# Two output projections computed in fp32r parts, and the branch products reordered by branch

### What does this kernel compute?

```python
# first block, mixer: three branches, each with its own output matrix and gate
y_a = h @ w_a_out            # gated memory (mLSTM), 512 wide
y_b = u @ w_b_out            # convolution, 512 wide
y_c = o @ w_c_out            # attention, 512 wide
merged = sigmoid(g_a) * y_a + sigmoid(g_b) * y_b + sigmoid(g_c) * y_c   # 256 x 1024
x = x + merged @ w_out                                                  # "wo", 1024 x 1024
# then a mixture of 16 experts

# second block, mixer
o = jnp.concatenate([oA, oB], axis=-1)                 # 256 x 1024
return jnp.einsum('bte,ed->btd', o, w_out)             # "wp", 1024 x 1024
# then a mixture of 64 experts with routing, and the final norm
```

### Which lines change?

`wo` and `wp` are computed in three fp32r products. The weights and the factors (`merged`, `oT2`) are each split into high (ScalarE copy) and low (VectorE subtraction). The branch products run by branch in the order attention, convolution, memory, with the transposes of the memory output between the first two; the pieces of `y` are packed by branch, so that there are six instead of eight. Half gate projections `g30`, `g31`, `g32` are dealt out between the attention and the memory heads. `wo` starts when its first quarter of `merged` is split. The explicit load of ScalarE's logarithm and exponential table behind the gates is dropped.

```diff
-N_MIX1, MIX1_SLOTS = 59, 9
+N_MIX1, MIX1_SLOTS = 57, 9
...
-            def project(name, src):
+            def project(name, high, low, w_high, factor):
                 outs = [(t, n, fill(f"{name}{t}{n}")) for t in range(TT) for n in range(2)]
                 for q in range(4):
-                    w = cols(piece(f"{name}{q}"), 0, 2, 1024)
+                    piece(f"{name}{q}")
+                    wh, wl = (cols(v, 0, 2, 1024) for v in (w_high[q], ring_r[slot_of(len(order) - 1)].ap()))
+                    pe.wait_ge(sem("w_rest"), split_weights(f"{name}{q}"))
+                    pe.wait_ge(sem("factor_low"), split_factor(factor(q)))
                     for t, n, ps in outs:
                         for kk in range(2):
                             k = 2 * q + kk
-                            last = pe.matmul(ps, src[:, k, t * P:(t + 1) * P],
-                                             w[:, kk, n * 512:(n + 1) * 512],
-                                             start=(k == 0), stop=(k == KD - 1))
+                            for i, (x, v) in enumerate(((high, wh), (low, wh), (high, wl))):
+                                last = pe.matmul(ps, x[:, k, t * P:(t + 1) * P], v[:, kk, n * 512:(n + 1) * 512],
+                                                 start=(k == 0 and i == 0), stop=(k == KD - 1 and i == 2))
...
+            half_of("g30", 0)
             pe.wait_ge(sem("gate_rows"), 1)
...
-                if h in (1, 2):
-                    half_of("g30", h - 1)
                 if h:
+                    half_of(("g30", "g31", "g31")[h - 1], h % 2)
                     memory(h - 1)
-            feature_major("g31")
+            half_of("g32", 0)
             memory(AH - 1)
-            feature_major("g32")
-            pe.wait_ge(sem("memory_normed"), 1)
-            for t in range(TT):
-                turn(f"memT{t}", [(h_t[:, t, h, :], P) for h in range(AH)])
...
+            half_of("g32", 1)
+            def branch(i, src):
+                for j in range(4):
+                    whole = piece(f"y{i}{j // 2}") if j % 2 == 0 else ring[slot_of(len(order) - 1)].ap()
...
+            pe.wait_ge(sem("oT_ready"), 4)
+            branch(2, oT)
+            pe.wait_ge(sem("memory_normed"), 1)
+            for t in range(TT):
+                turn(f"memT{t}", [(h_t[:, t, h, :], P) for h in range(AH)])
+            pe.wait_ge(sem("conv_out"), 1)
+            branch(1, uc)
+            pe.wait_ge(sem("memT_ready"), 2)
+            branch(0, hT)
+            project("wo", merged_high, merged_low, [wo_high[q % 2] for q in range(4)], lambda q: f"merged{q}")
...
-            act.preload_act_table_set("natural_log_exp_and_others")
+            for q in range(2):
+                weights_high(f"wo{q}", wo_high[q])
+            for j in range(4):
+                act.wait_ge(sem("merged_ready"), j + 1)
+                act.activation(merged_high[:, 2 * j:2 * j + 2, :], merged[:, 2 * j:2 * j + 2, :],
+                               ACT.Copy).then_inc(sem("factor_high"), 1)
+            for q in range(2, 4):
+                act.wait_ge(piece_used, order.index(f"wo{q - 2}") + 1)
+                weights_high(f"wo{q}", wo_high[q % 2])
...
-            for j in range(4):
-                for i in range(3):
+            for n, i in enumerate((2, 1, 0)):
+                for j in range(4):
                     dve.wait_ge(*full(f"y{j}{i}_"))
...
+                    if n == 1 and j % 2:
+                        weights_rest(f"wo{j // 2}", wo_high[j // 2])
+                    if n == 2:
+                        dve.nop().then_inc(sem("merged_ready"), 1)
+                        if j:
+                            merged_rest(j - 1)
+            merged_rest(3)
+            for q in range(2, 4):
+                weights_rest(f"wo{q}", wo_high[q % 2])
...
+            for q in range(2):
+                weights_rest(f"wp{q}", ring_r[slot_of(N_PIECES + q)].ap())
             dve.wait_ge(*full("wS"))
             steps.link(tt(vnew, uu[:, 4:8, :], cols(held("wS"), 0, 4, P), ALU.subtract))
...
+            for q in range(2, 4):
+                weights_rest(f"wp{q}", ring_r[slot_of(N_PIECES + q)].ap())
...
+            for half in range(2):
+                h4 = slice(4 * half, 4 * half + 4)
+                factor_low(f"oT2{half}", oT2_low[:, h4, :], oT2[:, h4, :], oT2_high[:, h4, :])
```

More of the change, by code:

```diff
@@ L93, in used_after_down @@
     return sum(2 * len(s) for _, s in GROUPS[:g + 2]) + sum(len(s) for _, s in GROUPS[:g + 1])
-N_PIECES = 43 + 24 + 18 * E1 + 21 + 3
+N_PIECES = 41 + 24 + 18 * E1 + 21 + 3
 VEC = dict(mix_g=8, conv_w=124, conv_b=4, ln_g=4, ln_b=4, a_g=4, cq_g=3, ckv_g=2, qn_g=96, kn_g=96,
@@ L248, in build @@
         w0 += TT * AH * AD
-        gtmp = cols(work, w0 + 1536, 2, 512)
         u_pad = cols(work, w0, 4, S + BK - 1)
@@ L263, in build @@
         h_t = cols(work, w0 + 1536, TT, AH, AD)
+        gtmp = work[:, w0 + 2560:w0 + 3072]
         w0 += 2 * CH * S
@@ L274, in build, with split_weights, split_factor @@
         part_high = [ring_r[MIX1_SLOTS + i].ap() for i in range(3)]
+        weights_split = by_parts + [f"{name}{q}" for name in ("wo", "wp") for q in range(4)]
+        factors_split = ["x"] + [f"merged{j}" for j in range(4)] + [f"oT2{half}" for half in range(2)]
+        def split_weights(name):
+            return weights_split.index(name) + 1
+        def split_factor(name):
+            return factors_split.index(name) + 1
         def branch_gate(i, j):
             return ring[MIX1_SLOTS + i].ap()[:, 512 * j:512 * (j + 1)]
+        at_parts = 5 * S + 8 * S
+        merged_high, merged_low = (cols(work_r, at_parts + 2048 * i, KD, S) for i in range(2))
+        wo_high = [work_r[:, at_parts + 2048 * i:at_parts + 2048 * (i + 1)] for i in (2, 3)]
+        assert at_parts + 4 * 2048 <= WORK
         ada_parts = gmod[:, D:2 * D]
@@ L334, in build @@
         egb = cols(work, 0 + 2048, GH, P)
+        oT2_high, oT2_low = cols(work_r, 0, KD, S), cols(work_r, 3 * (S + 3) * 4 + 12 * S + 1024, KD, S)
         lb, oml, scol1 = small[:, 32:36], small[:, 36:40], small[:, 40:48]
@@ L442, in parts_of @@
                 i = by_parts.index(name)
-                pe.wait_ge(sem("mix_rest"), i + 1)
+                pe.wait_ge(sem("w_rest"), i + 1)
                 high, low = cols(part_high[i % 3], 0, KD, S), cols(ring_r[slot_of(len(order) - 1)].ap(), 0, KD, S)
@@ L588, in _ @@
             pe.wait_ge(sem("c_ready"), 2)
-            pe.wait_ge(sem("x1_low"), 1)
+            pe.wait_ge(sem("factor_low"), 1)
             for i in range(1, 5):
@@ L692, in _ @@
                 complete(last, f"kq{h}")
-                if h in (1, 2):
-                    half_of("g30", h - 1)
                 if h:
+                    half_of(("g30", "g31", "g31")[h - 1], h % 2)
                     memory(h - 1)
-            feature_major("g31")
+            half_of("g32", 0)
             memory(AH - 1)
-            feature_major("g32")
-            pe.wait_ge(sem("memory_normed"), 1)
-            for t in range(TT):
-                turn(f"memT{t}", [(h_t[:, t, h, :], P) for h in range(AH)])
-            for j in range(4):
[L706 to L709, removed]
-                for i in range(3):
[L711 to L714, removed]
+            half_of("g32", 1)
+            def branch(i, src):
+                for j in range(4):
+                    whole = piece(f"y{i}{j // 2}") if j % 2 == 0 else ring[slot_of(len(order) - 1)].ap()
+                    w = cols(whole, 1024 * (j % 2), 4, S)
                     ps = fill(f"y{j}{i}_")
@@ L719, in _ @@
                                              src[:, k, :], start=(k == 0), stop=(k == 3))
-                    (release if i else complete)(last, f"y{j}{i}_")
-            pe.wait_ge(sem("merged_ready"), 4)
-            project("wo", merged)
+                    (release if j % 2 else complete)(last, f"y{j}{i}_")
+            pe.wait_ge(sem("oT_ready"), 4)
[8 more added lines that the diff above has]
+            project("wo", merged_high, merged_low, [wo_high[q % 2] for q in range(4)], lambda q: f"merged{q}")
             turn_x("xU", 2)
@@ L1001, in _ @@
             pe.wait_ge(sem("o_ready"), 1)
-            for t in range(TT):
-                for half in range(2):
+            for half in range(2):
+                for t in range(TT):
                     turn(f"oo{t}{half}", [(o_t[:, t, (4 * half + i) * P:(4 * half + i + 1) * P], P)
                                           for i in range(4)])
-            pe.wait_ge(sem("oT2_ready"), 4)
-            project("wp", oT2)
+            w_high = [ring_r[slot_of(N_PIECES + q)].ap() for q in range(4)]
+            project("wp", oT2_high, oT2_low, w_high, lambda q: f"oT2{q // 2}")
             turn_x("xW", 4)
@@ L1237, in mix_high @@
                         act.wait_ge(piece_used, order.index(by_parts[i - 3]) + 1)
-                    act.activation(part_high[i % 3], ring[slot_of(n)].ap(), ACT.Copy).then_inc(sem("mix_high"), 1)
```

(75 more changed lines are left out.)

### Where does the old version spend its time?

How to read it: one execution, slowest core, us unless ns; L and a number is a source line. 1 busy time by engine, 2 the same in 40 slices (tenths; PEclk the granted TensorE clock), 3 DMA queues, 4 the chain that set the end, 5 groups by cost and what they waited for, 6 DMA issues and landing times.

```text
span 1948.2 us, 25021 instructions
## 1 busy us (share of the span) xinstructions
PE 1780.9 (91%) x9242; PEld 898.6 (46%) x9242; DVE 510.0 (26%) x1112; ACT 322.2 (17%) x640; POOL 27.5 (1%) x37
## 2 busy tenths in 40 slices
PE   6999989688999998989989999987889999999996
PEld 5987777332222222222222288876444444444442
DVE  4874262300000000000000115743342222222222
ACT  3333320010000000000000122242211211222212
POOL 0000000000000000000000000021000000000000
PEclk9999999799999999999999999989899999999999
DMA  8774226279999999999999953200099999999995
GB/s 345 296 302 152 95 79 231 93 295 422 421 421 422 422 421 422 422 421 422 422 421 421 421 213 142 87 1 1 11 380 416 413 409 410 414 402 417 408 408 221
DMA packets 84181, 610.79 MB, mean 314 GB/s; under 512 B 9328, under 2 KB 9328, under 8 KB 10096
## 3 DMA queue, kind: packets, MB, share of 16 engines
q1 hardware_dynamic: 83936, 608.91, 76.8%
q10 hardware_dynamic: 144, 0.52, 0.1%
HBM read 702.72 MB, written 1.05 MB: 361 GB/s over the span
## 4 chain that ended last, share of the span: by engine, by line
PE 68%; DMA 21%; DVE 5%; ACT 3%; issue 2%; SPq 1%; DVEq 0%; ACTq 0%
PE bank L803 17%; DMA piece<-stream 16%; PE bank L1117 9%; PE bank L466 7%; PE bank L1128 5%; PE bank L454 4%; DMA piece<-experts 4%; PE bank L1094 3%; PE bank L500 3%; PE bank L1143 2%; PE bank L718 2%; PE bank L780 2%; PE bank L476 2%; PE bank L434 1%; PE bank L828 1%
## 5 line engine op out<-in xcount | busy, mean ns | idle before, releaser
L780 PE MATMUL bank<-piece,work 128*32 128x512 f32 x1536 | 312.4, 598 | 48.8 <-DMA piece<-stream 45.9
L803 PE MATMUL bank<-piece,work 128*32 128x512 f32 x768 | 332.2, 592 | 10.7 <-DMA piece<-stream 10.1
L1117 PE MATMUL bank<-piece,work 128*32 128x512 f32 (+1 forms) x1536 | 226.6, 594 | 0.9 <-issue 0.9
L803 PEld LDWEIGHTS bank<-piece,work 128*32 128x32 f32 x768 | 83.1, 110 | 258.9 <-issue 258.0
L780 PEld LDWEIGHTS bank<-piece,work 128*32 128x32 f32 x1536 | 72.3, 109 | 261.7 <-issue 132.8
L1117 PEld LDWEIGHTS bank<-piece,work 128*32 128x32 f32 (+1 forms) x1536 | 67.4, 119 | 142.4 <-issue 142.3
L1128 PE MATMUL bank<-piece,work 128*32 128x512 f32 (+1 forms) x768 | 123.5, 600 | 8.2 <-DMA piece<-experts 4.4
L1462 ACT ACTIVATE work<-bank 96x512 f32<-96x512 f32 x16 | 9.5, 593 | 588.8 <-PE bank L780 588.8
L2070 DVE COPY work<-bank 128x384 f32<-128x384 f32 x16 | 8.9, 558 | 368.6 <-PE bank L791 368.6
L466 PE MATMUL bank<-xnT,piece 128*128 128x256 f32 x480 | 105.2, 379 | 0.0
L466 PEld LDWEIGHTS bank<-xnT,piece 128*128 128x128 f32 x480 | 90.7, 190 | 12.4 <-issue 0.4
(11 more groups left out here) (387 smaller groups left out, 1762.1 us busy)
## 6 DMA issues: line engine op xcount, KB each, us to landing
piece<-stream SPq DMA_DIRECT2D x379, 1024.0 KB
piece<-experts SPq DMA_DIRECT2D x288, 1024.0 KB
cst<-const_pack SPq DMA_DIRECT2D x1, 1105.0 KB, 7.1
x_t<-x SPq DMA_DIRECT2D x1, 1024.0 KB, 5.0
result<-xn_t SPq DMA_DIRECT2D x2, 512.0 KB, 2.6
vec<-vec_pack SPq DMA_DIRECT2D x1, 598.5 KB, 8.1
gmod<-final_w ACTq DMA_DIRECT2D x1, 512.0 KB, 3.5
```

The costliest lines, as they stand in the source:

```text
L780: last = pe.matmul(bank[2 * m + i % 2][CAP * t:CAP * (t + 1), :], xe[i % 2][:, k, :], w[:, c, :], start=(k == 0), stop=(k == KD - 1))
L803: last = pe.matmul(bank[4 + half][CAP * j:CAP * (j + 1), :], hid1T[j % 2][:, f % 4, f // 4, :], w[:, ff, half * 512:(half + 1) * 512], sta ...
L1117: last = pe.matmul(H_BANK[width * i:width * (i + 1), :], xg2[g // 2 % 2][:, k, c:c + width], w[i][:, kk, :], start=(k == 0), stop=(k == KD ...
```

### What were the times without the change?

| what | value |
|---|---|
| median of three runs | 1949.81 us (1946.72 to 1950.86) |
| profiled execution, its own time | 1949.95 us |
| span in its trace | 1948.2 us |
| TensorE busy | 1780.9 us, 91% |
| weight loads busy | 898.6 us, 46% |
| VectorE busy | 510.0 us, 26% |
| ScalarE busy | 322.2 us, 17% |
| DMA engines busy, main queue | 76.8% |
| DMA piece<-stream in the chain of waits | 16% |
| mean granted TensorE clock | 0.977 |

### What did the forecast say?

TensorE was taken to bound both mixers, the DMA of the experts' weights the stretch behind them. Savings of 7.4, 6, 4.4, 1.5, 1.7 and 1 us less 1.3 make 20.7 us; with 2 given back, 1931 us, range 1925 to 1938.

### What happened to the run time?

New time over old: 0.9908, so faster.

The changed kernel takes 1930.76 us (median of four runs, 1927.93 to 1934.02), the kernel before 1948.83 us beside it (1946.72 to 1950.86). The ratio is 0.9908 with a 95% interval of 0.9886 to 0.9930, so the gain is 17.9 us, within 14 to 22 us. The profiled execution took 1928.89 us, its span in the trace is 1927.1 us.

A forecast was written before the change was run, and what follows sets the result against it.

The forecast's parts named there:

- the order: First mixer, TensorE: branch products run by branch and the projection starts without waiting for all of merged; 8.6 us saved.
- The idle time: First mixer, ahead of the branch products: attention product runs while memory heads are finished; some 4.4 us of TensorE idle go.
- low clock: First mixer's branch products, 43.77 us: perhaps 1.5 us of time at reduced clock saved.
- the wait for the merged branches: First mixer, between branch products and `wo`: TensorE's wait for all of merged goes, 1.7 us saved.
- earlier gaps: First mixer, before the branch products: filling TensorE's gaps with gate halves may save 1 us.
- The matmuls in parts, first projection: `wo` as 96 fp32r matmuls of 0.21 us each: 20.3 us instead of 27.75 us, 7.4 us saved.
- The second projection: `wp` in parts, starting at a lower clock and after its last factor's split: 6 us saved.
- the exposed split: Ahead of `wp`: the last factor must be split before TensorE starts, about 1.3 us exposed.
- The table load: Norm behind the first projection: dropping the explicit load costs 1.3 us back there.
- The strongest way to no gain: Both projections: weight splits hold TensorE some 4 us for each of eight pieces; 1950 to 1960 us; slower given 0.04.
- new waits: Small new waits on VectorE, for which 2 us of the summed saving were given back.
- What is won in either mixer: Behind both mixers: expert weights stream at DMA rate only once routing is done, so mixer savings should reach the end.

### Why was the prediction right, and which of its terms were not?

The forecast was 1931 us, between 1925 and 1938 us, and 1930.8 us was measured. Sign, size and the main mechanisms held. The single terms were off by up to 3.4 us in both directions, and that they cancelled is luck.

**The largest part of the gain is the new order on TensorE in the first mixer, 11.6 us by the traces; the parts give 7.7 us.** The attention and convolution products fill the time in which the memory heads are still finished, and the projection `wo` begins with the first quarter of the merged branches. With both projections back in plain fp32, `wo` still started 11.4 us earlier than in the kernel before (counted from the last table load that both programs share, 185.8 against 197.2 us). With the parts kept and only this order undone, the kernel took 1947.7 us, a ratio of 0.9988 to the kernel before instead of 0.9908. That overstates the order, since TensorE then waited for 11.3 us, against 6.5 us in the kernel before.

**The idle time.** The forecast put 8.6 us on the order: 4.4 of idle time, 1.5 of low clock, 1.7 of the wait for the merged branches and 1 for earlier gaps. Measured were 11.6 us: 9.9 us between the end of the last gate product and the start of `wo` (from 51.9 us down to 42.0 us of work without a gap) and 1.7 us before it. The idle time was read well, 6.5 us in three waits (3.3, 1.4 and 1.7 us) against 6.1. The clock was under-estimated, at 1.5 us: the branch products took 43.77 us at clock 0.95 before and 41.4 us at 1.00 after, 2.3 us, and the transposes another 0.7 us. With larger waits put into the changed kernel, 11.3 us of them cost 18.1 us at the end of `wo`, and the granted clock was 0.51 and 0.53 in the 6 us behind two of them; in the changed kernel, without them, it was 1.00 throughout. Not every wait has this price: the 1.7 us ahead of `wo` before the change left the clock at 1.00. The Trainium skill, page "TensorE: Matmul & The Clock Gate", section "What's actually happening", says that the default state of TensorE is throttled and that activity releases it. The low clock behind the long waits agrees with that.

**The matmuls in parts, first projection.** This is the step that was wrong in its size: the forecast took 0.106 us for an fp32r matmul of 256 columns, from 379 matmuls in 40 us, doubled it to 0.21 us for 512 columns and expected 7.4 us. The 40 us hold shorter ones too. The timeline of TensorE of the kernel before shows one projection piece by itself, between products of another kind:

```profile
54.58 1.93 PE L561 MATMUL bank<-piece,small 128*32 128x256 f32 x32
56.44 5.96 PE L454 MATMUL bank<-piece_r,work_r 128*128 128x256 f32 x48
62.24 1.84 PE L572 MATMUL bank<-small,gmod 128*128 128x1 f32 x16
```

The 48 fp32r matmuls take 5.80 us from start to start, 0.121 us each; the 32 small ones ahead of them take 0.058 us each, and they pull the mean of the window down. In the changed kernel's `wo`, at full clock, two and one records alternate:

```profile
322.03 0.63 PE L518 MATMUL bank<-work_r 128*128 128x512 f32 x2
322.49 0.39 PE L518 MATMUL bank<-piece_r,work_r 128*128 128x512 f32 x1
322.73 0.63 PE L518 MATMUL bank<-work_r 128*128 128x512 f32 x2
```

That is 0.70 us for three, 0.23 us each; 96 of them take 22.7 us to the end of the last, and the saving was 5.0 to 5.1 us. The Trainium skill, page "TensorE: Matmul & The Clock Gate", section "Back-to-back issue gap", gives the columns at 2.4 GHz plus 2.5 ns for the isolated gap between matmuls, by which 512 columns would take an estimated 0.216 us. These fp32r matmuls are 16 ns slower than that, and the plain fp32 ones of the same shape are not (27.7 us for 64 records, 0.43 us each, two times 0.216); the measurement decides.

**The second projection.** The forecast was 6 us. The stretch from the transposes of the mixer output to those of the next norm took 39.1 us in the mean of three traces with it plain and 36.5 us in the mean of four with it in parts: 2.6 us. `wp` itself got 4.9 us shorter (29.5 to 24.6 us in the mean), where the forecast had 7.3; 2 us of the difference is the 0.23 us per matmul, as above. It started 1.6 us later, counted from the start of the transposes; 1.3 us of this is the exposed split, as foreseen. And TensorE waited 0.65 us longer behind `wp` for the norm (5.66 against 5.01 us), which the forecast didn't have. Before, VectorE waits for the last block of the projection and is done with its residual 1.6 us after TensorE (`wp` ends at 1384.8 us):

```profile
1384.88 0.69 DVE L2325 TENSOR_TENSOR xnT<-bank,gmod 128x512 f32<-128x512 f32 x1 [0.24 <-PE bank L500]
1385.72 0.69 DVE L2327 TENSOR_TENSOR x_t<-x_t,xnT 128x512 f32<-128x512 f32 x1
```

After, the blocks come faster than VectorE's pairs of steps, and it is still at the block before when `wp` ends at 1363.2 us:

```profile
1362.37 0.69 DVE L2395 TENSOR_TENSOR xnT<-bank,gmod 128x512 f32<-128x512 f32 x1
1363.21 0.69 DVE L2397 TENSOR_TENSOR x_t<-x_t,xnT 128x512 f32<-128x512 f32 x1
1363.93 0.69 DVE L2395 TENSOR_TENSOR xnT<-bank,gmod 128x512 f32<-128x512 f32 x1
1364.77 0.69 DVE L2397 TENSOR_TENSOR x_t<-x_t,xnT 128x512 f32<-128x512 f32 x1
```

The low clock is not what made the parts worth less: against full clock `wp` lost 1.8 us to it when plain and 1.9 us in parts, in the mean. Counted from a common point 75 us ahead of the transposes, so that low clock in the steps between is counted too, the parts are worth 2.0 us instead of 2.6. With the high products put ahead of the split, so that TensorE waited 0.5 instead of 2.6 us, the stretch took 33.1 us. The timed runs with `wp` alone back in plain fp32 put the value of its parts at 7 us, give or take 6, so the 2.6 us rest on the traces.

**The table load.** Forecast 1.3 us of loss. There are two loads behind `wo`, one for the logarithm and one for the exponential, 2.56 us on TensorE's wait. With the early load put back, the wait fell from 6.75 to 4.19 us, but the stretch from `wo` to the experts differed by only 0.9 us in that pair and by 1.7 us over all traces, and the time of the whole didn't move (0.9906 against 0.9908). The direct cost was twice the forecast, what reached the experts was close to it in the mean, because full clock came back sooner in three of the six traces without the early load. The Trainium skill, page "ScalarE: Activation LUTs", section "What ACT_TABLE_LOAD costs", gives about 1283 ns for the load, and the trace agrees (1.28 us). The 1380 ns of draining that the section adds show in no row here: 0.02 us lie between a load and the instruction behind it, and two loads fewer shortened the wait by 2.56 us, twice 1.28.

**The splits on ScalarE and VectorE.** The strongest way to no gain was that they hold TensorE at every quarter. They don't: TensorE ran `wo` and `wp` each without a gap, and the start of `wo` is the same to 0.2 us with and without them. The 2 us that the forecast gave back for new waits weren't needed there; they made up for terms that were too large.

**The sum.** By these stretches of the traces, 11.6 + 5.1 + 2.6 - 1.7 = 17.6 us, against 17.9 us measured, within 14 to 22; the stretches can't be that exact. The forecast had 8.6 + 7.4 + 6 - 1.3 - 2 = 18.7 us: the order too small by 3.0, the projections too large by 2.3 and 3.4. What is won in either mixer reached the end, as forecast: from the first product of the 16 experts to the same early point of the second mixer the traces of all eight kernels need 859 to 860 us, and from the transposes of the second norm to the end 556 to 559 us, with no trend between plain and parts. What stays open is the split between order and parts in the time itself: plain projections with the new order gave a ratio of 0.9967, a gain of 6.4 us within 3 to 9.5, where the stretches of its trace give 9 us. By the times alone the order could be the smaller half.

### What carries over to other kernels?

Time won by filling a wait of TensorE can be more than the wait: it is also the half-clock matmuls behind it (here 11 us of waits cost 18 us, while a single wait of 1.7 us cost no clock). Take the rate of one kind of matmul from a run of nothing but that kind, start to start, and never from the count in a window that mixes kinds. When a product is replaced by several on split factors, let the first of them use what is ready first, so that the split of the last factor isn't exposed (one trace shows 2.6 us or more for it, the times don't resolve it).

### What was not expected of the hardware?

An fp32r matmul cost 14 ns more than its columns at 2.4 GHz with 256 columns (0.121 against 0.107 us) and 19 ns more with 512 (0.232 against 0.213 us), while plain fp32 cost 4 ns more in each of its two records (0.430 against 0.427 us, which is the time of 2 x 512 columns). Three fp32r products, 3 x 512 columns, thus took 81% of the time of one fp32 product (0.70 of 0.86 us), not 75%. The reason was not sought. The return of full clock varied between executions of unchanged code: `wp` in parts took 23.8, 23.9, 25.3 and 25.35 us in four traces, with the same wait of 2.6 us ahead of it. In the two quicker ones, 40 matmuls of the step ahead had run partly at the low clock (6.33 against 4.80 us). The time of the whole moves with the clock from run to run: of ten runs with both projections plain, the quickest four took 1937 to 1940 us at mean clocks of 0.977 to 0.979, the slowest two 1947 and 1948.5 us at 0.974. So differences under 5 us were better read from one stretch in several traces than from the times.
